# GpSimd's operand differences of the first feed-forward panels counted by their own semaphore

**Trace summary.** How to read it: one execution, slowest core, us unless ns; L and a number is a source line. 1 busy time by engine, 2 the same in 40 slices (tenths; PEclk the granted TensorE clock), 3 DMA queues, 4 the chain that set the end, 5 groups by cost and what they waited for, 6 DMA issues and landing times. The chain is left out here.

```text
span 2387.0 us, 35919 instructions
## 1 busy us (share of the span) xinstructions
PE 2315.0 (97%) x13412; PEld 1908.3 (80%) x13412; DVE 1532.4 (64%) x2532; ACT 1031.7 (43%) x1948; POOL 306.0 (13%) x286
## 2 busy tenths in 40 slices
PE   6999999999999999999999999999989999999998
PEld 3778688787777888888888887898768888788887
DVE  3533188777687777776779722335477777666687
ACT  4422177666243333333444533333354544444444
POOL 2493400001241000000000100121140000000011
PEclk9999999999999999999999999999999999999999
DMA  7142301001513333332855411102414444566553
GB/s 312 50 145 89 115 2 34 2 2 55 202 71 102 97 102 98 101 115 93 281 184 189 147 36 44 54 19 71 177 56 174 146 146 159 179 231 224 161 176 122
DMA packets 153667, 284.32 MB, mean 119 GB/s; under 512 B 11648, under 2 KB 59468, under 8 KB 150364
## 3 DMA queue, kind: packets, MB, share of 16 engines
q1 hardware_dynamic: 153500, 282.07, 34.9%
HBM read 215.69 MB, written 67.34 MB: 119 GB/s over the span
## 5 line engine op out<-in xcount | busy, mean ns | idle before, releaser
L2091 PE MATMUL ps<-ff_b_hi,ff_a_hi 128*128 128x512 f32 x448 | 174.7, 390 | 3.4 <-DVE ff_b_lo L2079 1.7
L2093 PE MATMUL ps<-ff_b_hi,ff_a_lo 128*128 128x512 f32 x448 | 174.3, 389 | 0.0
L2092 PE MATMUL ps<-ff_b_lo,ff_a_hi 128*128 128x512 f32 x448 | 174.3, 389 | 0.0
L2052 ACT ACTIVATE ff_a_hi<-ff_a_raw 128x512 fp32r<-128x512 f32 x112 | 70.7, 631 | 167.1 <-PE ps L2093 149.4
L1789 ACT ACTIVATE swiglu_w_hi<-swiglu_stage 128x512 fp32r<-128x512 f32 x110 | 69.1, 630 | 160.9 <-PE ps L1848 152.1
L1846 PE MATMUL ps<-ht_hi,swiglu_w_hi 128*128 128x512 f32 x352 | 137.7, 391 | 0.0
L321 POOL TENSOR_SCALAR msq<-sumsq 128x1 f32<-128x1 f32 (+1 forms) x26 | 9.6, 371 | 995.4 <-ACT junk L333 662.3
L1848 PE MATMUL ps<-ht_hi,swiglu_w_lo 128*128 128x512 f32 x352 | 137.0, 389 | 0.0
L1847 PE MATMUL ps<-ht_lo,swiglu_w_hi 128*128 128x512 f32 x352 | 136.9, 389 | 0.0
L2077 DVE TENSOR_TENSOR ff_a_lo<-ff_a_raw,ff_a_hi 128x512 fp32r<-128x512 f32 x112 | 80.7, 720 | 87.2 <-ACT ff_a_hi L2052 87.2
L446 DVE TENSOR_TENSOR w_lo<-stage,w_hi 128x2048 fp32r<-128x2048 f32 x23 | 59.0, 2564 | 112.3 <-ACT w_hi L442 112.2
(11 more groups left out here) (443 smaller groups left out, 6556.5 us busy)
## 6 DMA issues: line engine op xcount, KB each, us to landing
ff_a_raw<-ff_act_dram SPq DMA_DIRECT2D x112, 256.0 KB, 2.8
swiglu_a_raw<-swiglu_act_dram SPq DMA_DIRECT2D x77, 256.0 KB, 2.9
stage<-w_in SPq DMA_DIRECT2D x18, 1024.0 KB, 5.3
stage<-w_mod SPq DMA_DIRECT2D x16, 1024.0 KB, 4.8
ff_stage<-w_ff SPq DMA_DIRECT2D x16, 1024.0 KB, 5.4
ff_act_dram<-ff_act_sums SPq DMA_DIRECT2D x16, 1024.0 KB, 4.3
ff_act_dram<-ff_acts SPq DMA_DIRECT2D x16, 768.0 KB, 5.7
swiglu_stage<-w_gate SPq DMA_DIRECT2D x11, 1024.0 KB, 6.4
```

Of the source, the lines that this page charges most:

```text
L2052: act.activation(a_hi[r][:, :], a_raw[s % LOOK][:, :], ACT.Copy).then_inc(f.a2_hi, 1)
L2091: pe.matmul(bank, a_hi[r][:, cols], b_hi[r][:, :], start=first, stop=False)
L2092: pe.matmul(bank, a_hi[r][:, cols], b_lo[r][:, :], start=False, stop=False)
L2093: return pe.matmul(bank, a_lo[r][:, cols], b_hi[r][:, :], start=False, stop=last)
```

**Timings so far.**

| what | us |
|---|---|
| median of three runs | 2385.62 |
| lowest and highest run | 2383.22, 2393.42 |
| the profiled execution's own time | 2388.83 |
| its span | 2387.0 |
| PE busy in it | 2315.0 (97%) |
| DVE busy | 1532.4 (64%) |
| ACT busy | 1031.7 (43%) |
| POOL busy | 306.0 (13%) |
| one `mix_second`, first part, shortest, median and longest | 1.272, 1.288, 1.752 |
| one `mix_third`, first part, shortest, median and longest | 1.283, 1.446, 1.612 |

**Reference program.**

```
def _swiglu(h, w_gate, w_up, w_down):                      # first block
    return (jax.nn.silu(h @ w_gate) * (h @ w_up)) @ w_down

f = rmsnorm(h, pre_ff_g[l]) @ w_ff1[l]                     # second block
f = jnp.square(jax.nn.relu(f)) @ w_ff2[l]
```

**Patch.** A new semaphore `drawn` counts GpSimd's differences. `mix_second(j)` waits for VectorE's two differences of pair j alone, and `mix_third(j)` for `mix_second(j)`. TensorE's `turn_block` waits on `mixed` for the blocks made by VectorE and on `drawn` for those made by GpSimd. The arithmetic and the order of instructions on every engine stay the same.

```diff
-                f0.mixed, f0.turned, f0.hi7, f0.lo7 = 16, 24, 24, 24
+                f0.mixed, f0.drawn, f0.turned, f0.hi7, f0.lo7 = 8, 8, 24, 24, 24
...
             if g == 0:
                 pe.wait_ge(f.rows, f0.rows + 4 + j + 1)
+            elif g < 3:
+                pe.wait_ge(f.mixed, f0.mixed + 2 * j + g)
             else:
-                pe.wait_ge(f.mixed, f0.mixed + (2 * j + 1, 2 * j + 2, 8 + j + 1, 12 + j + 1)[g - 1])
+                pe.wait_ge(f.drawn, f0.drawn + 4 * (g - 3) + j + 1)
...
             def mix_second(pool, j):
                 a, d = half(j, 0), half(4 + j, 1)
                 pool.wait_ge(f.turned, f0.turned + 4 + j + 1)
-                pool.wait_ge(f.mixed, f0.mixed + 8 + j)
-                pool.tensor_tensor(d, d, a, ALU.subtract).then_inc(f.mixed, 1)
+                pool.wait_ge(f.mixed, f0.mixed + 2 * j + 2)
+                pool.tensor_tensor(d, d, a, ALU.subtract).then_inc(f.drawn, 1)
 
             def mix_third(pool, j):
                 b, d = half(j, 1), half(4 + j, 1)
-                pool.wait_ge(f.mixed, f0.mixed + 12 + j)
-                pool.tensor_tensor(b, b, d, ALU.subtract).then_inc(f.mixed, 1)
+                pool.wait_ge(f.drawn, f0.drawn + j + 1)
+                pool.tensor_tensor(b, b, d, ALU.subtract).then_inc(f.drawn, 1)
```

More of the change, by code:

```diff
@@ L1604, in seven @@
             if first is None:
-                names = ("sq", "ms", "rs", "scaled", "rows", "mixed", "turned", "hi7", "lo7", "w_sum", "w_hi", "w_lo", "made", "kept",
+                names = ("sq", "ms", "rs", "scaled", "rows", "mixed", "drawn", "turned", "hi7", "lo7", "w_sum", "w_hi", "w_lo", "made", "kept",
                          "joined", "silu_done", "acted", "act_sum", "sum_stored", "t_sum", "a2_hi", "a2_lo", "w2_hi", "w2_lo",
                          "step_done", "bank_done", "y_copy", "y_add")
-                (f.sq, f.ms, f.rs, f.scaled, f.rows, f.mixed, f.turned, f.hi7, f.lo7, f.w_sum, f.w_hi, f.w_lo, f.made, f.kept,
+                (f.sq, f.ms, f.rs, f.scaled, f.rows, f.mixed, f.drawn, f.turned, f.hi7, f.lo7, f.w_sum, f.w_hi, f.w_lo, f.made, f.kept,
                  f.joined, f.silu_done, f.acted, f.act_sum, f.sum_stored, f.t_sum, f.a2_hi, f.a2_lo, f.w2_hi, f.w2_lo,
@@ L1614, in seven @@
                 f.w2_in = [sem(f"ff_w2_in{i}") for i in range(LOOK)]
-                (f0.sq, f0.ms, f0.rs, f0.scaled, f0.rows, f0.mixed, f0.turned, f0.hi7, f0.lo7, f0.w_sum, f0.w_hi, f0.w_lo, f0.made, f0.kept,
+                (f0.sq, f0.ms, f0.rs, f0.scaled, f0.rows, f0.mixed, f0.drawn, f0.turned, f0.hi7, f0.lo7, f0.w_sum, f0.w_hi, f0.w_lo, f0.made, f0.kept,
                  f0.joined, f0.silu_done, f0.acted, f0.act_sum, f0.sum_stored, f0.t_sum, f0.a2_hi, f0.a2_lo, f0.w2_hi, f0.w2_lo,
@@ L1619, in seven @@
             else:
-                (f.sq, f.ms, f.rs, f.scaled, f.rows, f.mixed, f.turned, f.hi7, f.lo7, f.w_sum, f.w_hi, f.w_lo, f.made, f.kept,
+                (f.sq, f.ms, f.rs, f.scaled, f.rows, f.mixed, f.drawn, f.turned, f.hi7, f.lo7, f.w_sum, f.w_hi, f.w_lo, f.made, f.kept,
                  f.joined, f.silu_done, f.acted, f.act_sum, f.sum_stored, f.t_sum, f.a2_hi, f.a2_lo, f.w2_hi, f.w2_lo,
                  f.step_done, f.bank_done, f.y_copy, f.y_add) = (
-                     first.sq, first.ms, first.rs, first.scaled, first.rows, first.mixed, first.turned, first.hi7, first.lo7, first.w_sum,
+                     first.sq, first.ms, first.rs, first.scaled, first.rows, first.mixed, first.drawn, first.turned, first.hi7, first.lo7, first.w_sum,
                      first.w_hi, first.w_lo, first.made, first.kept, first.joined, first.silu_done, first.acted, first.act_sum,
```

**Predicted.** TensorE, waiting on VectorE in each feed-forward part, was taken as the bound; up to 2.65 us gained against up to 4 us lost, taken as +0.5 us, gave 2386 us, range 2380 to 2393 us.

**After the run.** The edit hardly moved the run time (+0.13%).

The changed kernel takes 2392.28 us (median of 22 runs, 2389.88 to 2395.11), the kernel before 2388.6 us in its 22 runs beside it. The ratio is 1.0013 with a 95% interval of 1.0008 to 1.0019: 3.1 us more, between 1.9 and 4.5 us (the ratio times 2388.6 us). It is slower by 0.13%, clear of the noise and within half a per cent. Runs of either kernel spread over 5 to 11 us, more than the difference.

What follows compares the result with a forecast made beforehand.

Steps and rivals of the forecast that it cites:

- the sum: Both feed-forward parts: later wait gained less early collisions paid, between -2.65 and +1.35 us, taken as +0.5 us.
- TensorE waits in two places: Each feed-forward part: TensorE waits 1.87 us for one VectorE row, then 1.75 or 0.90 us for a VectorE low part.
- The third differences (`mix_third`) start some 4.5 us earlier: GpSimd in each part: four `mix_third` start after about 1.5 us in place of 6.03 us, about 2 us off VectorE.
- the later wait of 1.75 and 0.90 us goes: TensorE behind the first products: its wait for VectorE's low part can go, at most 2.65 us for both parts.
- Two early differences cost about 1 us each: VectorE's chain of rows and differences: two early `mix_second` slow it, up to 2 us per part, 4 us in all.
- the third falls on reads of PSUM: Each part: the third early `mix_second` runs beside VectorE's PSUM reads, taken as unharmed, no cost.
- The collisions are not all full: Early `mix_second` beside VectorE differences: collisions likely but not all full, so +0.5 us was taken.
- No term for TensorE's clock: TensorE in both parts: the prediction gave no size for a change of its clock.
- The strongest way to the slower side: Early collisions come in full and the later wait moves as GpSimd's weight sums meet the same splits: about 2390 us.
- Two rivals: Experiments' other causes of the loss: added semaphore and its shifts, ratio about 1.0013; GpSimd's missing self-waits; no chances given.

**Why the prediction held in its range, and where its sum was too small.**

The prediction was 2386 us, no change, with 2380 to 2393 us, made when the kernel before had three runs and a median of 2385.62 us. The changed kernel took 2392.28 us beside 2388.6 us for the kernel before, within half a per cent, but a ratio of 1.0013 (1.0008 to 1.0019) is 3.1 us, and the sum had been 0.5 us. That the range held is in part luck: it was as wide as the spread of the runs, any sum between the prediction's bounds of -2.65 and +1.35 us would have fallen in it, and of the 6.3 us between 2386 and 2392.28 us 3.0 us are the median of the kernel before, which rose with more runs.

The main cause of the loss: two of the second differences that GpSimd makes in each feed-forward part (`mix_second`), started early, run beside VectorE's differences of the rows, for which TensorE is waiting. In the changed kernel's trace four VectorE differences took 1.64, 1.75, 1.76 and 1.63 us in place of 0.68 or 0.69 us, 2.0 us in each part, and the stretch in which TensorE waits for these rows became 2.02 us longer in each part. With only these two GpSimd differences cut to 8 of 512 columns, and everything else as changed, the VectorE differences took 0.69 us again, the stretch was as before to 0.02 us, and the whole went from 1.0013 to 0.9989 (0.9979 to 1.0000) of the kernel before.

- *TensorE waits in two places, neither for GpSimd's results.* Right: in both traces VectorE ends these waits. In the changed kernel the waits for the rows grew (1.87 to 2.82 us for one row and 0.91 to 1.98 us ahead of the next twelve turns in the first part, 2.70 to 4.71 us ahead of the twelve turns in the second), the later one went.
- *The third differences (`mix_third`) start some 4.5 us earlier, VectorE's weight splits run at their own pace and the later wait of 1.75 and 0.90 us goes, at most -2.65 us.* Right. They started 1.4 us behind VectorE's last difference in place of 6.2 us (710.04 to 711.42 us in the trace, 706.40 to 712.65 us before), the splits took 0.68 us each, TensorE's turn had no wait in either part, and the stretches up to it became 1.90 and 0.79 us shorter.
- *Two early differences cost about 1 us each, the third falls on reads of PSUM and harms nothing.* Right in each number: 0.95 and 1.06 us in the first part; beside the third, three of VectorE's writes of low parts, which read PSUM, took 1.88 us as before. The Trainium skill, page "SBUF — State Buffer", section "Who interferes with whom", says that a VectorE instruction with two SBUF inputs contends with a GpSimd instruction that reads SBUF, while one with at most one SBUF input, outside the two-port perf modes, does not. The Trainium skill, same page, section "Summary: rules for kernel authors", adds that the second of two such instructions to issue is blocked until the first finishes. The trace agrees with both: differences with both inputs in SBUF grew by about 1 us, nearly the 1.27 us of a GpSimd difference alone, a GpSimd difference that came second took 2.18 us, and low parts with one input in PSUM did not grow.
- *The collisions are not all full, so +0.5 us out of -2.65 to +1.35 us.* This is the term that was mis-sized. All four collisions came in full, 4.0 us. With all in full the prediction's own bounds gave +1.35 us.
- *No term for TensorE's clock.* After the longer wait it was granted 0.50 to 0.56, the lower level, for the first block products behind the rows, and in the changed trace that stretch took 0.7 us more in the first part and 0.2 us more in the second. With it the two parts of the changed trace come to +2.16 us. A kernel in which no row was delayed showed the same 0.7 us in its first part, so it may be chance in that trace; the three kernels with delayed rows all took longer here than the kernel before, by 0.49 to 0.72 us in the first part and 0.16 us in the second.
- *The strongest way to the slower side, about 2390 us: the collisions in full and the later wait moving onto GpSimd's weight sums.* The first half came, the second did not. GpSimd's first sum waited for the first weight split and started at 718.96 us, during the second split, which still took 0.68 us; the sum took 1.61 us in place of 1.29 us.

Two rivals fall. The added semaphore alone, with the start as before, gave 0.9994 (0.9985 to 1.0003). The changed kernel with GpSimd's waits for itself put back gave 1.0011 (1.0002 to 1.0021), the same loss.

Open: how much of the later gain reaches the end. Two kernels that took only that gain, by second differences of 8 columns behind all of VectorE's, had parts 2.96 and 2.63 us shorter in their traces, but the whole at 1.0002 (0.9993 to 1.0011) and 0.9996 (0.9985 to 1.0007). The work between the two parts, the same in all kernels, took from 980.5 to 985.3 us over the eight traces (from the third turn of the last kind in the first part to the first turn of a row in the second). The granted clock goes with this spread. Read over the 10 us from where it fell, it was 0.66 at two places in the two traces with 985.3 us, 0.83 at two places in the three traces with 982.0 to 982.2 us, and 0.83 at one place in the three traces with 980.5 to 981.0 us. So a single trace is moved by TensorE's clock, far from the change, by more than the whole effect; whether the change has a share in that is not shown.

**What to carry to other kernels.**

An engine with idle time is not free to start earlier: see first which operations of other engines it holds up in the new place, and whether a further engine waits for those. Here the early start let GpSimd's third differences begin almost 5 us sooner, which took away waits of 1.75 and 0.90 us, and cost 2 us in each part in a chain that TensorE waits for. The early operation beside which VectorE read PSUM was harmless; such stretches are the ones to try for early work, though no run here moved the two harmful operations there.

**What the runs showed of the hardware.**

A GpSimd operation and a VectorE operation with both inputs in SBUF hold each other up as wholes, and the profile shows the time held as duration, not as idle time. VectorE's difference of 0.69 us showed 1.75 us beside GpSimd, and GpSimd's 1.27 us showed 2.18 us where VectorE was first; a GpSimd operation on 8 columns, 0.29 us in one place, showed 1.11 us in another.

A GpSimd operation that waits for a count raised by the one before it started 1.42 us after that one's start, though the operation takes 1.27 us. Four of them, one of which VectorE held up to about 1.75 us, took 6.03 us with such waits and 5.48 us without.

TensorE's clock fell in places where it had no wait. In the trace of the kernel before, 16 matmuls of 33x256 took 3.72 us from 1468.04 us, and over the 10 us from 1472 us, all of them busy, the granted clock was 0.83; the kernel with the third differences held back had 0.66 there, the one with short second differences and one semaphore 1.00.
